# Raw weights of the row blocks loaded two tiles ahead, and attention's first two pairs started four products before the projections end

**Trace summary.** One profiled execution on the slowest core, in us unless ns is written; L12 is line 12 of the kernel. 1 busy time (PEld: TensorE's weight loads), 2 busy tenths in 40 slices (PEclk: granted clock), 3 DMA queues, 4 the chain that ended last, 5 costly groups with the idle time before them and its releaser, 6 DMA issues.

```text
span 1872.8 us, 26815 instructions
## 1 busy us (share of the span) xinstructions
PE 1839.6 (98%) x9891; PEld 1516.5 (81%) x9891; DVE 1082.3 (58%) x2229; ACT 694.9 (37%) x1392; POOL 575.9 (31%) x928
## 2 busy tenths in 40 slices
PE   9999999999999999999999989999998999999998
PEld 8888878888888887888878868888886777788887
DVE  6556465774666544582242223666754777776675
ACT  7321111233444432230020111435536667655553
POOL 2112222232642124102111122021215777544442
PEclk9999999999999999999999989999998999999999
DMA  6223242356897669935766658687777776867663
GB/s 193 99 78 116 66 125 78 113 170 239 303 268 245 211 166 204 199 122 143 171 192 203 201 173 268 203 258 236 208 228 243 224 222 221 268 218 242 231 231 113
DMA packets 294478, 360.18 MB, mean 192 GB/s; under 512 B 42950, under 2 KB 203622, under 8 KB 294316
## 3 DMA queue, kind: packets, MB, share of 16 engines
q1 hardware_dynamic: 227180, 231.57, 40.5%
q0 software_dynamic: 38224, 95.44, 17.4%
q10 hardware_dynamic: 28944, 31.47, 5.2%
HBM read 251.34 MB, written 133.75 MB: 206 GB/s over the span
## 4 chain that ended last, share of the span: by engine, by line
PE 88%; DMA 5%; DVE 2%; issue 2%; ACT 1%; SPq 1%; POOL 1%; ACTq 0%; POOLq 0%; DVEq 0%
PE banks L145 21%; PE banks L147 21%; PE banks L146 21%; PE banks L2604 3%; PE banks L2243 3%; PE banks L2244 3%; PE banks L2245 3%; PE banks L2566 2%; PE banks L2586 2%; PE banks L3199 1%; PE banks L3201 1%; DMA iraw<-in_w_in 1%; PE banks L2892 1%; DMA mzc<-fso 1%; PE banks L1109 1%
## 5 line engine op out<-in xcount | busy, mean ns | idle before, releaser
L145 PE MATMUL banks<-hT,wu 128*128 128x512 f32 (+1 forms) x528 | 204.5, 387 | 1.2 <-DVE wu L506 0.6
L147 PE MATMUL banks<-hT,wu 128*128 128x512 f32 (+1 forms) x528 | 202.3, 383 | 0.0
L146 PE MATMUL banks<-hT,wu 128*128 128x512 f32 (+1 forms) x528 | 202.2, 383 | 0.0
L145 PE MATMUL banks<-wub,iT 128*128 128x512 f32 x384 | 153.8, 401 | 8.9 <-DVE wub L1436 8.9
L147 PE MATMUL banks<-wub,iT 128*128 128x512 f32 x384 | 150.6, 392 | 0.0
L146 PE MATMUL banks<-wub,iT 128*128 128x512 f32 x384 | 150.5, 392 | 0.0
L2243 PE MATMUL banks<-fx,ft 128*128 128x512 f32 x336 | 130.9, 390 | 0.7 <-DVE fpart L2166 0.7
L2245 PE MATMUL banks<-fx,ft 128*128 128x512 f32 x336 | 130.7, 389 | 0.0
L2244 PE MATMUL banks<-fx,ft 128*128 128x512 f32 x336 | 130.7, 389 | 0.0
L145 PEld LDWEIGHTS banks<-hT,wu 128*128 128x128 f32 x528 | 99.3, 188 | 25.3 <-ACT ub L470 4.3
L147 PEld LDWEIGHTS banks<-hT,wu 128*128 128x128 f32 x528 | 99.2, 188 | 19.7
(11 more groups left out here) (329 smaller groups left out, 4529.9 us busy)
## 6 DMA issues: line engine op xcount, KB each, us to landing
hsum<-hT POOLq DMA_DIRECT2D x16, 1024.0 KB, 12.6
wa<-in_w_ada SPq DMA_DIRECT2D x48, 256.0 KB
iraw<-in_w_in SPq DMA_DIRECT2D x24, 512.0 KB, 5.9
wsum<-in_w_in POOLq DMA_DIRECT2D x18, 512.0 KB, 9.4
fts<-wsum SPq DMA_DIRECT2D x36, 256.0 KB, 3.6
yT<-sg POOLq DMA_DIRECT2D x32, 256.0 KB, 3.2
oraw<-yT SPq DMA_DIRECT2D x32, 256.0 KB, 5.1
xr<-in_x SPq DMA_DIRECT2D x16, 512.0 KB, 4.4
```

The costliest lines, as they stand in the source:

```text
L145: e.matmul(ps, lh, rh, start=first, stop=False)
L146: e.matmul(ps, lh, rl, start=False, stop=False)
L147: return e.matmul(ps, ll, rh, start=False, stop=last)
```

**Timings so far.**

| | us |
|---|---|
| median of 3 runs | 1871.11 |
| lowest and highest | 1870.59, 1873.95 |
| the profiled execution, its own time | 1874.66 |
| its span in the profile | 1872.8 |
| PE busy in that span | 1839.6 |

**Reference program.**

```python
proj = h @ w_in + b_in                       # nine blocks of 512 columns, and 16 gate columns
(na_q, na_k, na_v, na_z, ml_q, ml_k, ml_v, ml_o, ml_z, i_f, f_f, i_b, f_b) = split(proj)
na_out = neighbourhood_attention(na_q, na_k, na_v, rpb) * silu(na_z)   # 8 heads of 64, 8x16 windows on a 32x64 grid
qk = silu(centred_short_conv(concat([ml_q, ml_k]), conv_w, conv_b))
h_fwd, h_bwd = mlstm_chunkwise(...)          # a chunked recurrence, forward and backward
ml_out = norm((h_fwd + h_bwd) * sigmoid(ml_o)) * ml_norm_w * silu(ml_z)
y = concat([na_out, ml_out]) @ w_out
out = rmsnorm(x + gate * y, final_norm_w)
```

**Change tried.** Four things are done. First, SP's loads of raw weights are issued two tiles earlier from unit 15 on: `after[59]` at tile 57, and so on; at tile 56 nothing is added, since `after[56]` to `after[58]` are empty. The splits on ACT and DVE stay where they are. Second, the scores, lowering and exponential of pairs 0 and 1 move from product 82 to product 80. Third, the reciprocal and the scaling of pair 0 move from product 82 to 81, and those of pair 1 from behind product 83 to product 82. Fourth, tiles are given other places: `p0` to `p3` go from 191.625 to 127.75 KB, `tws6` from 128 to 191.625, `tfw`, `txr`, `v`, `ast`, `mask` and `tmhalf` to other places; no size changes.

```diff
+    def loads_at(self, n):
+        at = self.row0[0] + 12
+        return [y for y in ([n] if n < at else range(at, at + 3) if n == at else [n + 2]) if y < len(self.work)]
...
             states.sp(e, w, n + 1)
-            for x in range(*self.after[n]):
-                self.load(e, w, x)
+            for y in self.loads_at(n):
+                for x in range(*self.after[y]):
+                    self.load(e, w, x)
...
-            if j == self.N - 2:
+            if j == self.N - 4:
                 att.first_act(e, w)
...
-            if j == self.N - 2:
+            if j == self.N - 4:
                 att.first_dve(e, w)
...
-            if j == self.N - 2:
-                att.invert(e, w, 0)
+            if self.N - 3 <= j < self.N - 1:
+                att.invert(e, w, j - self.N + 3)
...
-            if j == self.N - 2:
-                att.first_pool(e, w)
+            if self.N - 3 <= j < self.N - 1:
+                att.scale(e, w, j - self.N + 3)
...
-            if j == self.N - 2:
+            if j == self.N - 4:
                 att.first_pe(e, w)
...
-        self.vr = [k.at(f"v{i}", 199.25 + 0.5 * i, [96, P]) for i in range(4)]
+        self.vr = [k.at(f"v{i}", 199.625 + 0.5 * i, [96, P]) for i in range(4)]
-        self.pr = [k.at(f"p{i}", (191.625 if i < 4 else 96) + 1.875 * i, [P, 480]) for i in range(8)]
+        self.pr = [k.at(f"p{i}", (127.75 if i < 4 else 96) + 1.875 * i, [P, 480]) for i in range(8)]
...
-            if 1 <= q < self.NP:
+            if 2 <= q < self.NP:
                 self.invert(e, w, q)
...
-            if 1 <= p - 1 < self.NP:
+            if 2 <= p - 1 < self.NP:
                 self.scale(e, w, p - 1)
...
-        self.ws = [k.at(f"tws{x}", (151, 159, 64, 72, 80, 88, 128, 40)[x], [P, 2, D], F32R) for x in range(KT)]
-        self.fw = k.at("tfw", 188.25, [P, D])
+        self.ws = [k.at(f"tws{x}", (151, 159, 64, 72, 80, 88, 191.625, 40)[x], [P, 2, D], F32R) for x in range(KT)]
+        self.fw = k.at("tfw", 128, [P, D])
...
-        self.xr, self.junk = at2("txr", 192.25, 196.25, [P, D]), k.at("junk", 168, [P, D])
+        self.xr, self.junk = at2("txr", 132, 57.5, [P, D]), k.at("junk", 168, [P, D])
```

More of the change, by code:

```diff
@@ L2269, in __init__ @@
         self.vm = two("vm", 40, 143, [P, 8, 2, P])
-        self.vr = [k.at(f"v{i}", 199.25 + 0.5 * i, [96, P]) for i in range(4)]
+        self.vr = [k.at(f"v{i}", 199.625 + 0.5 * i, [96, P]) for i in range(4)]
         self.sr = [k.at(f"s{i}", 48 + 1.875 * i, [P, 480]) for i in range(4)]
         self.yr = [k.at(f"y{i}", 55.5 + i, [P, 256]) for i in range(2)]
-        self.pr = [k.at(f"p{i}", (191.625 if i < 4 else 96) + 1.875 * i, [P, 480]) for i in range(8)]
+        self.pr = [k.at(f"p{i}", (127.75 if i < 4 else 96) + 1.875 * i, [P, 480]) for i in range(8)]
         self.er = [k.at(f"e{i}", 57.5 + 0.375 * i, [P, 96]) for i in range(8)]
         self.ptr = [k.at(f"pt{i}", 111 + 2 * i, [P, W]) for i in range(4)]
-        self.st = k.at("ast", 201.25, [P, 128, 3])
+        self.st = k.at("ast", 201.625, [P, 128, 3])
         places = proj.reserved + fast.places
@@ L2409, in first_act @@
         self.raise_e(e, w, 1)
-    def first_pool(self, e, w):
-        self.scale(e, w, 0)
     def raise_e(self, e, w, p):
@@ L2915, in __init__ @@
         at2 = lambda name, a, b, shape, dt=F32: [k.at(f"{name}{i}", x, shape, dt) for i, x in enumerate((a, b))]
-        self.ws = [k.at(f"tws{x}", (151, 159, 64, 72, 80, 88, 128, 40)[x], [P, 2, D], F32R) for x in range(KT)]
-        self.fw = k.at("tfw", 188.25, [P, D])
+        self.ws = [k.at(f"tws{x}", (151, 159, 64, 72, 80, 88, 191.625, 40)[x], [P, 2, D], F32R) for x in range(KT)]
+        self.fw = k.at("tfw", 128, [P, D])
         self.raw = at2("traw", 121, 116, [P, W])
-        self.mask, self.mhalf = k.at("mask", 203.0625, [P, 2, P]), k.at("tmhalf", 203, [P, 4])
+        self.mask, self.mhalf = k.at("mask", 203.1875, [P, 2, P]), k.at("tmhalf", 203.125, [P, 4])
         self.kC = at2("kC", 136, 0, [P, 4, 2 * P])
```

**Forecast.** PE, busy for 98% of the span, was taken to bound the kernel, so only its gaps and half clock counted. Gains of 2.0 + 11.3 + 0.6 = 13.9 us from 1871.11 gave 1857.2 us, range 1852.5 to 1862.0.

**Outcome.** Faster: a run takes 0.76% less time than it did.

The changed kernel takes **1856.86 us** in the median of 4 runs (1856.3 to 1857.07). The kernel before, run beside it, takes 1870.85 (4 runs, 1868.8 to 1873.95). The ratio is 0.9924, with a 95% interval from 0.991 to 0.9938: 14.0 us less. The forecast was 1857.2, in a range from 1852.5 to 1862.0.

A forecast was written before the change was run, and what follows sets the result against it.

The forecast's parts named there:

- Part 1a: Units 15 to 19 loaded two tiles ahead, at tile 64: 2.0 us gained, bounds +3.0 and -1.6.
- Part 1b: Units 20 to 23 loaded ahead, at tile 84: stalls and half clock gone, 11.3 us gained, bounds 8.8 and 11.3.
- SP's two new waits: Loading units 20 to 23: waits end by about 1066 and 1068; work queued behind is 1 to 2 us late.
- the splits don't pace tile 84: Rival denied here: ACT and DVE, one unit per tile, end 4 us after PE is ready; 1863.7 us, chance 0.05.
- the steps of the state are not slowed: Rival denied here: SP's waits at tiles 79 and 80 delay four state steps, 4.1 us each; 1876.1 us, chance 0.02.
- the stall doesn't turn up again in the state's chain: Rival denied here: tile 84's stall turns up whole in the state's chain; 1868.5 us, chance 0.02.
- the 2.23 us wait: PE's wait before tile 64: between 0 and 2.2 us would go; 1.2 us gained was taken.
- the ring-order rule: Before tile 64, `skC` starts behind unit 19 and lands at 950.8: -1.6 us; as rival 1863.3 us, chance 0.12.
- Part 2: Attention's start, with work of the first pairs moved earlier: 0.6 us gained, bounds -0.6 and +4.8.
- The rule on the table load: Attention's start on ACT: 2.66 us per table change, work takes 7.7, output 44 is 2 us late; -1.4 us.
- Part 3: Tiles given other places: other addresses, no other waits, 0 us; were a cover missing, at most 2.7 us lost.
- The clock rival: The clock stays up at attention's start, where the moved work then gives 4.8 us; 1853.0 us, chance 0.15.

The follow-up runs named there:

- mo_loads: Against the kernel before: only units 20 to 23 loaded two tiles ahead, units 15 to 19 and attention as before; 1860.73 us, ratio 0.9936.
- loads_only: Against the kernel before: the loads two tiles ahead, attention and places as before; 1856.03 us, ratio 0.9907.
- third group: The last four of twelve experiments, run side by side, sharing their runs of the kernel before (median 1872.43 us of 9).
- attention_only: The changed kernel with its loads put back as in the kernel before, leaving the attention part; 1872.34 us, ratio 0.9994.
- own_place: The changed kernel, but the first two pairs' turned probabilities are read out to a place of their own; 1856.23 us, ratio 0.9918.
- own_place_first: As own_place, and ACT reads out pair 0 ahead of pair 2's exponentials; 1856.22 us, ratio 0.9913.
- after_again: The changed kernel with no edit, run again in a later group; 1858.38 us, ratio 0.9924 to the kernel before.
- after_third: The changed kernel with no edit, run once more in the third group; 1855.87 us, ratio 0.9907 to the kernel before.
- unit19_stays: The changed kernel, but unit 19 is loaded where it was, behind the first `skC`; 1859.42 us, ratio 0.9929.
- nv_loads: Against the kernel before: only units 15 to 19 loaded two tiles ahead, units 20 to 23 and attention as before; 1868.91 us, ratio 0.9978.
- loads_only_again: Against the kernel before: the loads two tiles ahead, attention as before, run again in the third group; 1856.5 us, ratio 0.9919.
- before_again: The kernel before with no edit, for a second profile; 1872.73 us, span 1870.9.
- pool_as_before: The changed kernel, but POOL scales pair 0 at product 82 and pair 1 behind the last store, as before; 1860.44 us, ratio 0.9931.

**Why the prediction was right, and which terms were off.**

**Which wait ends where: right in parts 1a and 1b.** Tile 84 stands right behind the step with no idle time and at full clock, unit 19 went out at 941.6 and `skC` behind it, and both tiles needed what the text said they need. Unit 23's low part left 3.8 us of room where 4 were forecast. The reasoning on SP's two new waits held too: the `CD` stores are late, and a tile has room for it. So of the rivals, the splits don't pace tile 84, the steps of the state are not slowed, and the stall doesn't turn up again in the state's chain.

**Part 1b: 11.3 forecast, 11.7 in the profile, 12.0 +/- 1.3 over the runs.** The stalls were 8.8 of it and the half clock behind them 2.5; the remaining 0.4 of the profile isn't assigned. mo_loads, which moves these loads alone, has neither a wait nor a stretch at half clock there.

**Part 1a: 2.0 forecast, 3.1 in the profile, 3.5 +/- 1.0 over the runs: under-sized.** The step that failed is the one on the 2.23 us wait. It gave tile 64 1.2 of them, since I let `skC` land at 947.2 and let the convolution's wait go only in part. `skC` landed at 942.23 + 4.6 = 946.8, and the convolution waited 0.66 us, not 2.79, so all of the wait went (in two later profiles of these loads PE waits 0.40 us for the low part and 0.18 for `skC`). From the ring-order rule (the Trainium skill, DMA: Bandwidth & Descriptors, Queues, rings and completion order) the prediction worked out `skC` at 950.8 and this part at -1.6. The trace does not speak against the order: unit 19 landed at 946.1 and `skC` 0.7 us behind it. What was wrong is the sum, which put unit 19's whole 5.96 us ahead of the whole 2.9 of `skC`. From issue to landing the two ran side by side, 4.5 and 4.6 us, so that `skC` took 1.7 us more than its median of 2.9, not 5.96. And of these 1.7 PE saw 0.15, since before `skC` had lain ready.

**Part 2: 0.6 forecast, not to be told from 0.** After against loads_only gives 0.6 in the medians of the third group, 0.0 over all runs; attention_only gives 0.9 +/- 1.7. Two steps of this term were wrong. I kept the 1.41 us before the first transposes; over three profiles of after it was 0.20, 1.0 and 1.27. I had ACT alone late next, before the second head of the second transposes; it was DVE for 1.40 and ACT for 0.75 in one execution, and 0.33 and 1.85 in another. Both come from one chain, whose links own_place and own_place_first show one by one: the store of output 44 lands, output 47 can be read out, and behind it stand DVE's lowering and ACT's table load. Both edits further down only handed the wait on. The rule on the table load (the Trainium skill, ScalarE: Activation LUTs, What ACT_TABLE_LOAD costs) has 2.66 us for a change, drain included; the trace does not agree: in after the row starts at 1411.86 and the exponential at 1413.15, 1.29 us later, with no further idle time. So the row of before was the right price.

**Part 3: 0, right.** No wait of the moved tiles turned up, and the loads alone, which leave the places, are as fast.

**The sum: 13.9 forecast, 14.0 in the runs of the result, 15.9 +/- 1.2 over all runs.** The time was hit to 0.3 us in part by luck. The median of before that the sum was taken from, 1871.11, came from three runs and lies 1.6 us under the mean of 44, and the parts were 2 us short; the two errors cancelled.

**The clock rival** (0.15) did not come true as put: the clock falls at attention's start in every profile of every kernel. But how long it stays down varies, and that is what hides part 2. From DVE's last read-out into `fso` before output 44's to the 20th `y` of attention, the two rows below of after are 103.06 us apart, and in after_again the same two 106.28:

```profile
1369.30 0.69 DVE L2131 SCALAR_TENSOR_TENSOR fso<-banks,fpart 128x512 f32<-128x512 f32 x1 [0.42 <-PE banks L2251]
...
1472.36 0.29 DVE L2499 TENSOR_TENSOR y<-banks,z 128x128 f32<-128x128 f32 x1 [0.78 <-PE banks L2607]
```

PE's waits at the start sum to 2.6 us in the one and 3.1 in the other. The half clock lasted 6.8 us and 13.7, and half of that difference is 3.4, which with the waits' 0.4 makes 3.9, 0.7 more than the 3.2 between the two (some of the waits lie inside the half clock, where the clock costs nothing). Over all fourteen profiles the stretch goes with the half clock's length:

| half clock, us | the stretch, us, by kernel |
|---|---|
| 3.4 | attention_only 101.5, after_third 103.1 |
| 6.8 | after 103.1, own_place 103.6, unit19_stays 103.6, nv_loads 103.9, loads_only 104.1 |
| 10.2 | loads_only_again 104.9, mo_loads 104.9, before_again 105.2, before 105.9 |
| 13.7 | own_place_first 105.8, pool_as_before 106.3, after_again 106.3 |

At the same length the kernels with the moved pairs are about 0.6 us shorter (6.8 us: 103.4 against 104.0 in the mean), which is what was forecast, but rests on three profiles against two: at 3.4 us two profiles with the same moved pairs differ by 1.6, and the length itself makes far more from one execution to the next. So the 0.6 is not shown. Whether the moved pairs make long stays rarer stays open: 3.4, 6.8 and 13.7 in three profiles of after, 6.8 and 10.2 in two of the loads alone.

**What to carry to other kernels.**

A stall at the head of a row block that is the end of a circle (load, split, state, store, next load) is undone by taking the loads out of the circle, and its price is the idle time and the half clock behind it: both belong in the sum. Where a chain starts at one landing (here the store of output 44), taking away a wait further down can just move it to the next engine, as it did twice here; ask what the first link waits for. For a term under 1 us compare profiles at the same length of the half clock, or many runs; and take the base of a forecast from more than three.

**What was not expected of the hardware.**

- The stay at 1.2 GHz at the same place of the same kernel lasted 3.4, 6.8 and 13.7 us in three executions, with PE idle for 3.7, 2.6 and 3.1 us around its start. The scatter of the runs goes with the clock: the 40 runs of before beside the experiments have mean clocks from 0.990 to 0.996, and those at 0.992 take 1874.1 us in the mean (9 runs), those at 0.994 1871.8 (14). At which place the clock was lower, runs without a profile don't tell.
- attention_only fell to half clock at tile 64 as well (3.4 us), and so did mo_loads (3.4 us); they waited 2.27 and 2.30 us there, and before and before_again, which kept full clock, 2.23 and 2.56.
- A store that was issued 1.1 us earlier landed no earlier (pool_as_before): output 44's took 3.5 us from issue to landing in after and 5.3 there. The traffic around it is the likely reason, with a DMA share of 1.01 from 1406 to 1408 against 0.77 in after, but no run varies it alone.
